# Linear attention fed from unnormed rows, its norm factor put on the products; chunk states in two parts; top-k rounds placed ahead

## The diff under test

The rows of the GLA's norm are made from x times the gain alone, while the MLP's last quarters are added to x; the factor 1/rms of each token is applied to z, q, k and r by VectorE as it takes them out of PSUM, and to v by ScalarE with a scale per token. The four squares are folded to one 512-column sum (GpSimd and VectorE), summed by one matmul and by four of one column for the token factors, behind the z block. The modulation columns move behind the z block too, into another bank. The softplus work is split and moved a block earlier. The chunk products signal in two parts, and Silu works from SBUF. In the mixer, top-k rounds are taken before keys, before queries and before the third rotation, and one round less follows the third score. The diff, cut:

```diff
@@ -314,7 +314,7 @@
         LAST_NORM = 6
         FOLDED = (0, 1, 2, 3, 4, 5, 6)
 
-        WHOLE = (0, 1, 3)
+        WHOLE = (0, 1, 2, 3)
 
         def ssq_before(n):
 
@@ -403,6 +403,14 @@
             dve.wait_ge(n_fold, folds_before(n) + 1)
             dve.tensor_tensor(two(sq[:, 0]), two(sq[:, 0]), third_square(n), ALU.add).then_inc(n_fold, 1)
 
+        def last_folds(dve, n):
+
+            dve.wait_ge(n_sq, 4 * n + 4)
+            dve.wait_ge(n_fold, folds_before(n) + 2)
+            dve.tensor_tensor(sq[:, 0], sq[:, 0], sq[:, 1], ALU.add).then_inc(n_fold, 1)
+            dve.wait_ge(n_fold, folds_before(n) + 3)
+            dve.tensor_tensor(sq[:, 0, 0:S], sq[:, 0, 0:S], sq[:, 0, S:2 * S], ALU.add).then_inc(n_fold, 1)
+
         def act_std(act, n, bank):
 
             act.wait_ge(n_ssq, ssq_before(n + 1))
...
@@ -487,11 +495,11 @@
         EPS_ROW = rstd[:]
         V_ROOT = at_["a_rcol"]
 
-        def token_sums(pe):
-
-            pe_ssq(pe, 0, 3, 6)
+        def token_sums(pe, n=0, bank=6):
+
+            pe_ssq(pe, n, 3, bank)
             for t in range(TT):
-                last = pe.matmul(ps[:, 7, t:t + 1], sq[:, 0, t * P:(t + 1) * P], ones[:, 0:1], start=True, stop=True)
+                last = pe.matmul(ps[:, bank + 1, t:t + 1], sq[:, 0, t * P:(t + 1) * P], ones[:, 0:1], start=True, stop=True)
             last.then_inc(v_sum, 1)
 
         def eps_row(dve):
@@ -504,6 +512,14 @@
             act.wait_ge(v_sum, 1)
             alink(act, act.activation(V_ROOT[:], ps[:, 7, 0:TT], ACT.Ln, bias=pc("eps"), scale=1.0 / D))
             act.activation(V_ROOT[:], V_ROOT[:], ACT.Exp, scale=-0.5).then_inc(n_std, 1)
+
+        def gla_roots(act):
+
+            act.wait_ge(v_sum, 2)
+            root = con[:, IDENT + 100:IDENT + 104]
+            alink(act, act.activation(root, ps[:, 5, 0:TT], ACT.Ln, bias=pc("eps"), scale=1.0 / D))
+            alink(act, act.activation(root, root, ACT.Exp, scale=-0.5))
+            act_std(act, 2, 4)
         v_sum = sem("v_sum")
 
         def dve_norm_x(dve, n, gain, k):
...
@@ -954,11 +970,9 @@
             mlp_in(pe, i, u, u % 2, b0 + 2 * u - 1, (b0 + 1) % 2)
             mlp_out(pe, i, u - 1, (u - 1) % 2, b0 + 2 * u, b0 % 2)
 
-            def after(q):
-                if q >= 2:
-                    pe_ssq(pe, n, q - 2, 2 * 1)
-
-            mlp_out(pe, i, u, u % 2, b0 + 2 * u + 1, (b0 + 1) % 2, after=after)
+            mlp_out(pe, i, u, u % 2, b0 + 2 * u + 1, (b0 + 1) % 2)
+            if i == 0:
+                return
             ada_pe(pe, i, 0)
             pe_ssq(pe, n, 2, 2)
             pe_ssq(pe, n, 3, 2)
@@ -989,9 +1003,14 @@
             mlp_act_in(act, i, u, u % 2, b0 + 2 * u - 1, (b0 + 1) % 2)
             act.preload_act_table_set("natural_log_exp_and_others")
             for q in range(4):
-                if q == 3:
+                if q == 3 and i == 1:
                     next_hi(act, b0 + 2 * u + 3, (b0 + 1) % 2)
                 act.wait_ge(m_add, 4 * (MLP_UNITS * i + u) + q + 1)
+                if i == 0:
+                    for k in (2 * q, 2 * q + 1):
+                        act.activation(h_hi[:, k, :], x[:, k, :], ACT.Copy, scale=pc("norm_mix", KT + k)).then_inc(n_hi, 1)
+                    if q == 3:
+                        next_hi(act, b0 + 2 * u + 3, (b0 + 1) % 2)
                 act_square(act, n, q, x)
 
         def mlp_dve_add(dve, i, u, q, b):
...
@@ -1040,11 +1059,31 @@
                 turn(it)
             u = MLP_UNITS - 1
             mlp_dve_in(dve, i, u, u % 2, b0 + 2 * u - 1, (b0 + 1) % 2)
-            for q in range(4):
-                if q == 3:
-                    dve_fold(dve, 2 * i + 2)
-                mlp_dve_add(dve, i, u, q, b0 + 2 * u + 1)
-            next_lo(dve, b0 + 2 * u + 3, (b0 + 1) % 2)
+            if i == 0:
+                def low_rows(q):
+
+                    for k in (2 * q, 2 * q + 1):
+                        dve.wait_ge(n_hi, KT + k + 1)
+                        dve.scalar_tensor_tensor(out=h_lo[:, k, :], in0=x[:, k, :], scalar=pc("norm_mix", KT + k),
+                                                 in1=h_hi[:, k, :].bitcast(F32), op0=ALU.mult, op1=ALU.subtract).then_inc(n_app, 1)
+
+                mlp_dve_add(dve, i, u, 0, b0 + 2 * u + 1)
+                mlp_dve_add(dve, i, u, 1, b0 + 2 * u + 1)
+                low_rows(0)
+                mlp_dve_add(dve, i, u, 2, b0 + 2 * u + 1)
+                low_rows(1)
+                mlp_dve_add(dve, i, u, 3, b0 + 2 * u + 1)
+                low_rows(2)
+                low_rows(3)
+                dve_fold(dve, 2)
+                next_lo(dve, b0 + 2 * u + 3, (b0 + 1) % 2)
+                last_folds(dve, 2)
+            else:
+                for q in range(4):
+                    if q == 3:
+                        dve_fold(dve, 2 * i + 2)
+                    mlp_dve_add(dve, i, u, q, b0 + 2 * u + 1)
+                next_lo(dve, b0 + 2 * u + 3, (b0 + 1) % 2)
 
 
         g_ev, g_log, g_xr, g_x2, g_b, g_e1, g_e2, g_qk = map(sem, (
...
@@ -1105,15 +1144,18 @@
 
             for j in range(N_GLA):
                 b = b0 + j
-                if j == 1:
-                    pe.wait_ge(mod_set, 1)
                 if j >= 2:
                     pe.wait_ge(g_ev, j - 1)
                 if 5 <= j < 9:
                     pe_token_block(pe, b, b % 2, j % 2)
                 else:
                     pe_block(pe, b, b % 2, HH, j % 2, rows=rows if j == 0 else None, ntiles=1 if j == 0 else 2)
+                if j == 0:
+                    ada_pe(pe, 0, 0)
+                    ada_pe(pe, 0, 1)
+                    token_sums(pe, 2, 4)
                 if j == 1:
+                    pe.wait_ge(mod_set, 1)
                     logits(0)
                 if j == 3:
                     logits(1)
@@ -1135,8 +1177,9 @@
                 pe.wait_ge(g_ac, 2 * h + 2)
                 for d in range(2):
                     for i, n in enumerate(chunks_of(d)):
-                        last = pe.matmul(chunk_bank(h, d, i), gl["g_kt"][:, d, n, :], gl["g_v"][:, n, h * 256:h * 256 + 256], start=True, stop=True)
-                    last.then_inc(g_ckv, 1)
+                        ins = pe.matmul(chunk_bank(h, d, i), gl["g_kt"][:, d, n, :], gl["g_v"][:, n, h * 256:h * 256 + 256], start=True, stop=True)
+                        if i >= 1:
+                            ins.then_inc(g_ckv, 1)
                 bank = half_of(h)
                 pe.wait_ge(g_as, h + 1)
                 pe.wait_ge(g_st, 2 * h + 1)
...
@@ -1172,8 +1215,10 @@
                             act.wait_ge(g_qk, 1)
                     act.activation(gl["g_x"][:, h, :], ps[:, 4 + h, :], ACT.Identity, bias=pc("gla_b", 4 * d + h)).then_inc(g_xr, 1)
                 act.wait_ge(g_xr, GLA_H * (d + 1))
+                alink(act, act.activation(gl["g_t"][:], gl["g_x"][:], ACT.Abs))
+
+            def softened(d):
                 t = gl["g_t"][:]
-                alink(act, act.activation(t, gl["g_x"][:], ACT.Abs))
                 alink(act, act.activation(t, t, ACT.Exp, scale=-1.0))
                 act.activation(t, t, ACT.Ln, bias=1.0).then_inc(g_x2, 1)
 
...
@@ -1205,25 +1250,29 @@
             for j in range(N_GLA):
                 b = b0 + j
                 act.wait_ge(block_done, b + 1)
-                if j == 0:
-                    act.activation(gl["g_z"][:], ps[:, 0, :], ACT.Copy).then_inc(g_ev, 1)
-                elif j < 5:
-                    t, i = ("g_q", 2 * (j - 1)) if j < 3 else ("g_k", 2 * (j - 3))
-                    act.activation(gl[t][:, 0, i:i + 2, :], pair_(j % 2), ACT.Copy, scale=GLA_DK ** -0.5 if j < 3 else 1.0).then_inc(g_ev, 1)
-                elif j < 9:
+                if 5 <= j < 9:
                     c = 256 * (j - 5)
-                    act.activation(gl["g_v"][:, :, c:c + 256], pair_(j % 2).rearrange("p a (b n) -> p (a b) n", n=256), ACT.Copy).then_inc(g_ev, 1)
-                else:
+                    if j == 5:
+                        act.wait_ge(g_ev, 5)
+                    for t in range(TT):
+                        src = ps[:, 2 * (j % 2) + t // 2, (t % 2) * 256:(t % 2) * 256 + 256]
+                        ins = act.activation(gl["g_v"][:, t, c:c + 256], src, ACT.Copy, scale=con[:, IDENT + 100 + t:IDENT + 101 + t])
+                    ins.then_inc(g_ev, 1)
+                next_hi(act, b + 2, b % 2)
+                if j >= 9:
                     i = 2 * (j - 9)
-                    act.activation(gl["g_r"][:, i:i + 2, :], pair_(j % 2), ACT.Silu).then_inc(g_ev, 1)
-                next_hi(act, b + 2, b % 2)
+                    act.wait_ge(g_ev, j + 1)
+                    act.activation(gl["g_r"][:, i:i + 2, :], gl["g_r"][:, i:i + 2, :], ACT.Silu)
                 if j == 1:
                     gates(0)
+                    softened(0)
+                if j == 3:
+                    exps(0)
                 if j == 4:
-                    exps(0)
+                    gates(1)
                 if j == 5:
```

(74 more changed lines are left out.)

## The computation

```python
def rmsnorm(x, g):                     # the norm ahead of gla_mixer
    return x * rsqrt(mean(x * x) + EPS) * g

def gla_mixer(h, w_in, w_gate_up, b_gate, out_g, w_o):      # h = rmsnorm(x, norm_mix[1])
    proj = h @ w_in
    q, k, v, r, z = jnp.split(proj, ...)
    q = q.reshape(B, S, GLA_HEADS, GLA_DK) * (GLA_DK ** -0.5)
    ...
    logit = jnp.einsum('bsir,ire->bsie', z, w_gate_up) + b_gate
    logg = (jax.nn.log_sigmoid(logit) / GATE_TAU).reshape(B, S, 2, GLA_HEADS, GLA_DK)
    o_f = gla_chunked(q, k, v, logg[:, :, 0])
    o_b = flip(gla_chunked(flip(q), flip(k), flip(v), flip(logg[:, :, 1])))
    o = rmsnorm(o_f + o_b, out_g).reshape(B, S, GLA_V)
    o = o * jax.nn.silu(r)
    return o @ w_o

# gla_chunked: b = cumsum(logg) in each chunk; qe = q*exp(b), ke = k*exp(-b); masked qe ke^T v, plus
# qe @ state, with state = decay * state + kd^T v from chunk to chunk
# in the mixer: score = sum_h w_h * relu(q_idx k_idx), and _, sel = lax.top_k(score, 256 or S // 4)
```

## Where the time went without the edit

| what | value |
|---|---|
| time, median of 3 (lowest to highest) | 2015.6 us (2013.61 to 2022.86) |
| the profiled execution: time, span | 2016.82 us, 2015.0 us |
| busy TensorE / VectorE / ScalarE / GpSimd | 1974.9 / 1125.8 / 755.8 / 575.9 us |
| granted TensorE clock, whole span | 0.991 |
| granted clock and TensorE busy, 600 to 622 us (norm and z) | 0.84, 20.28 of 22 us |
| the same, 622 to 700 us (projections) | 1.00, 77.07 of 78 us |
| the same, 757 to 806 us (chunk states, outputs) | 1.00, 47.41 of 49 us |
| the same, 1300 to 1325 us (mixer, first scores) | 0.93, 21.38 of 25 us |

### Profiler output for the unedited kernel

The page is one execution under the profiler, slowest core; times in us unless marked ns, Lnnn a source line. Parts: engine busy times, 40 slices in busy tenths (PEclk is TensorE's granted clock), DMA queues, the critical chain, the costliest instruction groups (busy, mean ns, idle before and its releaser), DMA issues.

```text
span 2015.0 us, 24182 instructions
## 1 busy us (share of the span) xinstructions
PE 1974.9 (98%) x9506; PEld 1626.3 (81%) x9506; DVE 1125.8 (56%) x1155; ACT 755.8 (38%) x845; POOL 575.9 (29%) x514
## 2 busy tenths in 40 slices
PE   9999999999999999999999999999999989999996
PEld 7766788888887988888888878788888888888885
DVE  6798355455565537454555566772344474545545
ACT  6665332232234534332322334345553352232322
POOL 1100289994000000289993012522310100000000
PEclk9999999999999999999999999999999999999998
DMA  6300144443312220154443214412123212223231
GB/s 226 103 21 1 63 148 166 167 146 104 104 63 105 94 95 32 63 188 162 147 150 104 83 63 133 114 49 78 64 86 110 102 59 101 95 97 104 83 104 42
DMA packets 32878, 202.42 MB, mean 100 GB/s; under 512 B 3872, under 2 KB 4000, under 8 KB 10144
## 3 DMA queue, kind: packets, MB, share of 16 engines
q1 hardware_dynamic: 26080, 168.83, 24.3%
q0 software_dynamic: 6720, 32.51, 5.1%
HBM read 191.89 MB, written 2.10 MB: 96 GB/s over the span
## 4 chain that ended last, share of the span: by engine, by line
PE 93%; DVE 4%; ACT 2%; issue 1%; DMA 0%; POOL 0%; DVEq 0%; SPq 0%; ACTq 0%
PE ps L261 26%; PE ps L262 26%; PE ps L263 26%; PE ps L693 2%; PE ps L1627 1%; PE ps L680 1%; PE ps L291 1%; PE ps L293 1%; PE ps L292 1%; PE ps L1611 1%; PE ps L669 1%; PE ps L668 1%; PE ps L384 1%; PE ps L1154 1%; PE ps L634 0%
## 5 line engine op out<-in xcount | busy, mean ns | idle before, releaser
L223 ACT ACTIVATE w_hi<-w_raw 128x2048 fp32r<-128x2048 f32 x142 | 272.1, 1916 | 671.6 <-PE ps L263 671.6
L231 DVE TENSOR_TENSOR w_lo<-w_raw,w_hi 128x2048 fp32r<-128x2048 f32 x139 | 323.1, 2325 | 148.7 <-ACT w_hi L223 146.6
L261 PE MATMUL ps<-h_hi,w_hi 128*128 128x512 f32 (+1 forms) x976 | 386.5, 396 | 11.1 <-DVE h_lo L472 3.7
L262 PE MATMUL ps<-h_lo,w_hi 128*128 128x512 f32 (+1 forms) x976 | 377.4, 387 | 0.0
L263 PE MATMUL ps<-h_hi,w_lo 128*128 128x512 f32 (+1 forms) x976 | 377.3, 387 | 0.0
L261 PEld LDWEIGHTS ps<-h_hi,w_hi 128*128 128x128 f32 x976 | 186.0, 191 | 52.8 <-issue 12.1
L394 POOL TENSOR_TENSOR sq<-sq 128x1024 f32<-128x1024 f32 x9 | 29.3, 3254 | 696.4 <-ACT sq L363 576.5
L1423 POOL TENSOR_SCALAR ada_t<-ada_w,prm 128x256 f32<-128x256 f32 x192 | 219.6, 1144 | 13.9 <-DMA ada_w<-in_ada 13.0
L263 PEld LDWEIGHTS ps<-h_hi,w_lo 128*128 128x128 f32 x976 | 186.1, 191 | 37.0
L262 PEld LDWEIGHTS ps<-h_lo,w_hi 128*128 128x128 f32 x976 | 186.5, 191 | 35.1 <-issue 1.2
L1006 DVE TENSOR_TENSOR x<-x,ps 128x1024 f32<-128x1024 f32 x128 | 155.6, 1216 | 80.9 <-PE ps L263 80.9
(11 more groups left out here) (335 smaller groups left out, 3229.2 us busy)
## 6 DMA issues: line engine op xcount, KB each, us to landing
w_raw<-in_wb SPq DMA_DIRECT2D x153, 1024.0 KB, 4.9
ada_w<-in_ada POOLq DMA_DIRECT2D x24, 1024.0 KB, 5.3
a_sw<-a_g POOLq DMA_DIRECT2D x20, 128.0 KB, 2.7
x<-in_xT SPq DMA_DIRECT2D x4, 512.0 KB, 8.1
out_T<-x SPq DMA_DIRECT2D x4, 512.0 KB, 2.8
x_rot<-x_g POOLq DMA_DIRECT2D x12, 128.0 KB, 3.0
w_raw<-in_wb SPq DMA_DIRECT2D x4, 256.0 KB, 6.3
b_k<-b_k POOLq DMA_DIRECT2D x4, 256.0 KB, 5.3
```

The lines of the kernel that those rows point to most:

```text
L223: act.activation(w_hi[:, slot], w_raw[:, slot], ACT.Copy).then_inc(hi_done, 1)
L231: dve.tensor_tensor(w_lo[:, slot], w_raw[:, slot], w_hi[:, slot].bitcast(F32), ALU.subtract).then_inc(split_done, 1)
L261: pe.matmul(out, w[0], h[0], start=start, stop=False)
L262: pe.matmul(out, w[0], h[1], start=False, stop=False)
```

## Expected

TensorE, busy 98% of the span, was taken to bound the kernel. Gains of 6.7 - 2 + 1.1 + 0.9 + 3.5, about 10 us, with perhaps 1 more from the mixer's clock, gave 2004.5 us, range 1999 to 2010.

## Measured

The kernel needs nearly the same time, 0.36% less.

The changed kernel takes 2010.55 us (median of 11 runs, 2008.35 to 2014.24), the kernel before 2017.47 us (11 runs, 2013.61 to 2024.2). The ratio is 0.9964 with a 95% interval of 0.9954 to 0.9974: 6.9 us faster by the medians, where 11.1 us were forecast. The profiled execution has a span of 2008.0 us, against 2015.0 before.

A forecast was written before the change was run, and what follows sets the result against it.

The forecast's parts named there:

- The norm's seam: From the MLP's end to block 1, ahead of linear attention: 19.3 us become 12.6, a gain of 6.7.
- a fallen clock: Behind 48 single-column products in a row in that seam: the clock falls, giving back some 2 us of the gain.
- The z block: First product behind the MLP: six rows ready while the MLP runs, so 24 matmuls 0.23 us apart take 5.5 us.
- The softplus moved ahead: In the projections: an earlier softplus removes the 1.1 us wait in the value blocks, really for low weights behind a scan.
- The eight norm products on VectorE: In the projections: they fit between VectorE's scans; no gain of their own was given.
- The chunk states in two parts: In linear attention: states start one small product earlier, taking perhaps 0.9 of the 1.6 us they cost TensorE.
- The mixer's rounds: Top-k rounds leave the space ahead of the first score maximum and the fourth: say 3.5 of 4.1 us go.
- perhaps 1 from the clock: In the mixer: perhaps 1 us more from clock kept there.
- The rival that was written down: Norm products of 1.2 us between TensorE's blocks (9.8 us), block 1 at half clock (11): about 2026 us; slower 0.04.
- eight squares: In the seam before the change: TensorE sums eight squares behind 26 modulation columns, taking 3.5 us.

## Afterwards

### Why the prediction was wrong

The forecast was 2004.5 us (1999 to 2010), 11 us less than before; measured are 2010.55 us, 6.9 us less than the 2017.47 us of the kernel before and 0.55 above the range. The direction was right, the size was not. The main cause is TensorE's clock, which fell to half speed behind a row of single-column products.

- **The norm's seam, forecast at 6.7 us less 2 for a fallen clock: this is the step that failed, in the size of two terms.** The stretch from the MLP's end to the gate products went only from 30.16 to 28.19 us in the changed kernel's trace, and only to 29.77 in a second trace of the same seam code (that of the kernel with the mixer's old order); 25.5 were forecast. The order of work was as forecast: z starts at the MLP's end, and VectorE's folds end 1.1 us before TensorE asks for them. But behind 5.5 us of single-column modulation products the granted clock fell to 0.50, the sums took 3.4 us instead of 1.7, and block 1, the first weight block behind z, 12.5 (13.6 in the other trace) instead of 10.9. That is 3.3 to 4.4 us where 2 were allowed for. Of the 2.7 us that the changed kernel's seam falls short of its forecast this is 1.3, and the z block (next point) is 1.4; in the other trace the seam falls 4.3 us short, and sums and block 1 are 2.4 of it. That the products in a row bring the fall is shown: with the same products spread through the z block the clock stayed at 1.00, the stretch took 23.97 us (about 1.1 us of the gain is the wait in z, which the products then fill), and the kernel 2005.0 us, 12.4 below the kernel before and 5.5 below the changed one.
- **The z block, forecast at 5.5 us, with six rows ready before the MLP ends.** It took 6.9; the sixth low row was ready only 2.2 us behind the MLP's end. Two of VectorE's low rows ran beside GpSimd's fold and took 3.56 us, which delayed x's last quarter; with the fold moved to VectorE they took 1.41 us and z 5.4. Mending it alone did not shorten the seam in its trace (29.96 us), as the clock fell earlier, already within the products in a row; that kernel took 2007.67 us, 2.9 below the changed one, and its trace does not show where.
- **The softplus moved ahead, forecast at 1.1 us.** Between the gate products and the next norm the trace got 3.0 us shorter, of which 1.7 are the chunk states, measured with the states changed and the norm as before; 1.3 are left for the wait in the value blocks, which is gone; the softplus was not moved alone, so this is a difference and not a measurement. The eight norm products on VectorE did fit in.
- **The chunk states in two parts, forecast at 0.9 us of 1.6.** They gave 1.7: VectorE starts 0.43 us sooner in each of four heads (1.13 us behind the first chunk product instead of 1.56), which is the whole wait. The head start was mis-sized by half.
- **The mixer's rounds, forecast at 3.5 us and perhaps 1 from the clock.** With the old order put back the kernel took 2014.03 us, 3.5 slower than the changed one. In the traces the order is worth 2.4 us, where 3.5 were forecast (TensorE's 4.1 us of waits there became 1.9), and 1.4 more were a clock of 0.93 that the trace of before had and the old order in the changed kernel had not.
- **What was not in the sum: the clock in a seam that the change does not touch.** Behind the second MLP the eight sums took 5.38 us instead of 3.68 in the changed kernel's trace, 1.7 us. The clock falls there in all six traces, with the old norm as well; in two of them, one with the old norm, it falls already in the sums, and three traces with the new norm lack that, so the price varies from run to run and is no part of the change's price that these runs could show.

The rival that was written down, the norm products between TensorE's blocks and block 1 wholly at half clock, came true only in part: block 1 lost 1.6 to 2.7 of the 11 us, the norm products none of the 9.8. Its terms, added to the forecast, give 2025.3 us and not 2026, and the "eight squares" that the prediction has TensorE sum are eight instructions for four sums; neither changes the forecast.

### What to carry to other kernels

When low-width products are gathered into one stretch on TensorE, their price is not only their own time: look at the granted clock behind them, since the fallen clock left no wait and no idle time in the profile here. Spreading such work between full products, above all where TensorE waits for rows, cost no wait here and was worth 5.5 us, against 6.9 for the whole change. And before a chain of VectorE work is put under another engine's tail, see which GpSimd instruction runs in the same microseconds.

### What the runs showed of the hardware

- VectorE and GpSimd on SBUF at once: two scalar_tensor_tensor of 512 columns with both inputs in SBUF took 3.56 us with GpSimd's 2.72 us fold beside them and 1.41 us without. GpSimd ended at 601.04, and the second of the two, which alone took 2.90 us, ended at 601.59, 0.55 us behind it; a row with nothing beside it took 0.74. The additions to x, which read PSUM and SBUF, kept their 1.22 us beside the same fold in the kernel before. The mixer's third rotation shows it too: in the kernel before its two products start 1.65 us behind a GpSimd instruction of 4.62 us on the weights and end 1.15 us behind its end, about the length of both; in the changed kernel they start 0.44 us ahead of one of 4.72 us and end 0.55 us behind its end, about the length of one. The Trainium skill's page "SBUF — State Buffer", section "SBUF: two separate sides", says that a VectorE operation with two SBUF inputs and a GpSimd operation that reads SBUF share one pair of ports, which whoever starts first holds for its whole instruction. By that rule the second row had to wait until 601.04, and the trace agrees to within 0.2 us, as 0.55 us are a little less than a row.
- The clock's fall comes at the same kind of place but not at the same time: in the three traces with the modulation's single-column products in a row behind z the granted clock over 606 to 612 us was 0.96, 0.89 and 0.62, and the seam took 28.19, 29.77 and 29.96 us. A single trace of such a place is one draw, not its price.
